# The attention's key and value projections ahead of the last four value panels of the RWKV branch

### What does this kernel compute?

```python
def reference(x, mem, positions, norm_mix, w_in, ...):
    h = x
    hn = rms_norm(h, norm_mix[l])
    proj = hn @ w_in[l]
    q, k, v, p_rwkv, gates = jnp.split(proj, [...], axis=-1)
    q = rope(rms_norm(q.reshape(B, S, ATT_HEADS, ATT_HEAD_DIM), att_q_norm[l]), positions)
    k = rope(rms_norm(k.reshape(B, S, ATT_KV_HEADS, ATT_HEAD_DIM), att_k_norm[l]), positions)
    v = v.reshape(B, S, ATT_KV_HEADS, ATT_HEAD_DIM)
    o_att = window_sink_attention(q, k, v, att_sinks[l]) @ w_att_o[l]
    o_rwkv = rwkv7_time_mix(p_rwkv, rwkv_mu[l], ...) @ w_rwkv_o[l]
    g_att, g_rwkv = jnp.split(jax.nn.sigmoid(gates), 2, axis=-1)
    h = h + (g_att * o_att + g_rwkv * o_rwkv) @ w_mix_out[l]
    h = h + memory_cross_attention(rms_norm(h, norm_cross[l]), rms_norm(mem, norm_mem[l]), ...)
    h = h + swiglu(rms_norm(h, norm_ffn[l]), w_ffn_in[l], w_ffn_out[l])
```

### What does the change do?

The four attention panels (`ak`, `av`) stand ahead of the last four `v` panels in the load order and on TensorE; ScalarE's copies out of their bank come at quarter 51 instead of after `key_roots`. The transposes of the last value group (`turn_tiles(3)`) go from the first attention key panel to a place four pairs of matmuls into the query panels. The order of the PSUM banks (`USES`) follows. Small tensors move into areas that are dead at their time: positions into `lg`, sines and cosines into `X`, `akT` and `avT` into `lw`, `vnat` into `avT`, and two of the softmax into the constants. The ring keeps 7 slots.

```diff
-ORDER = (["lw", "la"] + ["k"] * 4 + ["w2a2"] + ["k"] * 4 + ["v"] * 8 + ["ak"] * 2 + ["av"] * 2
+ORDER = (["lw", "la"] + ["k"] * 4 + ["w2a2"] + ["k"] * 4 + ["v"] * 4 + ["ak"] * 2 + ["av"] * 2 + ["v"] * 4
          + ["aq"] * 8 + ["xg"] * 2 + ["r"] * 8 + ["g2"] + ["gates"] * 32 + ["att_o"] * 8 + ["rwkv_o"] * 8
...
 USES = (["lora", "kv_raw0_0", "kv_raw0_1"] + [f"lora2_{p}" for p in range(PAIRS)]
-        + ["k0", "k1", "kv_raw1_0", "kv_raw1_1", "kv_raw2_0", "kv_raw2_1", "k2", "k3", "v0", "v1", "kv_raw3_0", "kv_raw3_1",
-           "akv", "v2", "v3"]
+        + ["k0", "k1", "kv_raw1_0", "kv_raw1_1", "kv_raw2_0", "kv_raw2_1", "k2", "k3", "akv", "kv_raw3_0", "kv_raw3_1",
+           "v0", "v1", "v2", "v3"]
         + narrow_uses("aq") + ["xg_raw0", "xg_raw1", "r_raw0", "r_raw1", "xg", "r_raw2", "r_raw3", "r0", "g2", "r1"] + narrow_uses("gates") + narrow_uses("att_o") + narrow_uses("rwkv_o")
...
         band = sb("band", 1)
-        posi, posf = sb("posi", P, dt=I32), sb("posf", P)
-        trig = sb("trig", 2, P)
         rs = sb("rs", S)
         lw, lg = sb("lw", 2, S + 1), sb("lg", 2, CH + 1)
+        posi = lg[:, :, :].rearrange("p a b -> p (a b)")[:, 0:P].bitcast(I32)
         kT, vT = sb("kT", PAIRS, S + 1), sb("vT", PAIRS, S + 1)
...
         nrb, nrk, state, wsb, usb, yc = (chain[:, PAIRS * n:PAIRS * n + PAIRS, :] for n in range(3, 9))
-        ln, sm = sb("ln", 4, PAIRS), sb("sm", 4, PAIRS)
-        akT, avT = sb("akT", 2, P), sb("avT", 2, P)
+        ln, sm = (cst[:, n:n + 4 * PAIRS].rearrange("p (a b) -> p a b", a=4) for n in (C_RESET, C_RESET + 4 * PAIRS))
+        akT, avT = (lw[:, :, :].rearrange("p a b -> p (a b)")[:, n * 2 * P:(n + 1) * 2 * P].rearrange("p (a b) -> p a b", a=2)
+                    for n in range(2))
         by_tokens = sb("by_tokens", 2, NC)
         last_rows = sb("last_rows", 1)
-        vnat, oT = sb("vnat", 2, P), qT
+        vnat, oT = avT, qT
...
         ang, turns, red = Xf[:, 0:P], cut(Xf, P, 2 * P, 2), cut(Xf, 3 * P, 2 * P, 2)
+        trig, posf = cut(Xf, 5 * P, 2 * P, 2), Xf[:, 7 * P:8 * P]
         gf = flat(gates[:, :, :])
...
                 elif n == 1:
-                    pool.dma_start(posi[:, :], a["positions"].broadcast_to([P, P])).then_inc(s["pos_in"], 16)
+                    pool.dma_start(posi, a["positions"].broadcast_to([P, P])).then_inc(s["pos_in"], 16)
                 elif n == 2:
...
                 four_tiles(2, j, b)
+            pe.wait_ge(s["hn_ready"], KD)
+            b = use("akv")
+            for j in range(4):
+                project(lambda i: b[:, j * P:(j + 1) * P], late)
             b = raws(3)
...
-            pe.wait_ge(s["hn_ready"], KD)
-            b = use("akv")
-            for j in range(4):
-                project(lambda i: b[:, j * P:(j + 1) * P], late)
-                if j == 0:
-                    turn_tiles(3)
-            all_of(narrow("aq", mine, turn_last=False))
+            queries = narrow("aq", mine, turn_last=False)
+            for _, _ in zip(range(KW // 2), queries):
+                pass
+            turn_tiles(3)
+            all_of(queries)
             def turn_shifted(dst, name, own):
...
+            def keys_and_values():
+
+                panels("av", 2)
+                copy(flat(akT[:, :, :]), bank("akv")[:, 0:2 * P])
+                copy(flat(avT[:, :, :]), bank("akv")[:, 2 * P:4 * P]).then_inc(s["kv_out"], 1)
+                act.wait_ge(s["kv_out"], 1)
+                act.sem_inc(bank_read("akv"), 1)
+
             fourth = lambda n: slice(2 * n, 2 * n + 2)
...
                     kv_raw(q // 16 - 1, 1)
+                if q == 51:
+                    keys_and_values()
                 if q == 19:
...
-            panels("av", 2)
-            copy(flat(akT[:, :, :]), bank("akv")[:, 0:2 * P])
-            copy(flat(avT[:, :, :]), bank("akv")[:, 2 * P:4 * P]).then_inc(s["kv_out"], 1)
-            act.wait_ge(s["kv_out"], 1)
-            act.sem_inc(bank_read("akv"), 1)
             act.wait_ge(s["kv_turned"], 8)
...
             act.wait_ge(s["trig_arg"], 1)
-            go(trig[:, :, :], red, ACT.Sin).then_inc(s["trig_ready"], 1)
+            go(trig, red, ACT.Sin).then_inc(s["trig_ready"], 1)
             fills_before("v_T")
...
             v_.tensor_tensor(last_rows[:, :], stack[:, 31:32], stack[:, 63:64], ADD).then_inc(s["last_rows"], 1)
-            link(v_.tensor_copy(posf[:, :], posi[:, :]))
-            link(v_.tensor_scalar(ang, posf[:, :], freq, None, MUL))
+            link(v_.tensor_copy(posf, posi))
+            link(v_.tensor_scalar(ang, posf, freq, None, MUL))
             v_.tensor_scalar(turns[:, 0, :], ang, 1 / TWO_PI, 0.25, MUL, ADD)
```

### What does the profiler show before the change?

How to read it: one execution, slowest core, us unless ns; L and a number is a source line. 1 busy time by engine, 2 the same in 40 slices (tenths; PEclk the granted TensorE clock), 3 DMA queues, 4 the chain that set the end, 5 groups by cost and what they waited for, 6 DMA issues and landing times.

```text
span 834.0 us, 14354 instructions; the slowest of 8 cores (827.1 to 835.0 us)
## 1 busy us (share of the span) xinstructions
PE 719.9 (86%) x6394; PEld 404.7 (49%) x6394; DVE 237.8 (29%) x360; ACT 177.3 (21%) x294; POOL 47.8 (6%) x46
## 2 busy tenths in 40 slices
PE   5999999999999999998999999997666666666565
PEld 3877879455655555564465786442222212212111
DVE  3749856864413332113710341200000000000000
ACT  4474844032322111021200112210000000000000
POOL 0445321000000000000000000000000000000000
PEclk9999999999899999999999999999999999999999
DMA  8965647998487998999999999999999999999995
GB/s 264 333 197 182 173 156 224 289 333 268 147 275 257 332 347 261 308 339 322 344 344 346 333 336 342 344 344 322 343 342 344 333 339 340 342 344 332 331 347 187
DMA packets 44396, 250.00 MB, mean 300 GB/s; under 512 B 3952, under 2 KB 4080, under 8 KB 17840
## 3 DMA queue, kind: packets, MB, share of 16 engines
q1 hardware_dynamic: 43744, 246.14, 88.7%
q0 software_dynamic: 448, 2.88, 1.1%
q10 hardware_dynamic: 144, 0.08, 0.0%
HBM read 248.83 MB, written 0.26 MB: 299 GB/s over the span
## 4 chain that ended last, share of the span: by engine, by line
PE 58%; DMA 35%; DVE 5%; ACT 1%; issue 1%; SPq 0%; ACTq 0%; DVEq 0%
PE st L492 20%; DMA ring<-in_panels 13%; PE mb L521 7%; PE st L464 6%; DMA MTT<-in_panels 5%; DMA hn<-in_panels 4%; DMA ring<-in_out_panels 4%; DMA vT<-in_out_panels 4%; DMA vecs<-in_panels 4%; PE st L895 4%; PE st L550 2%; PE st L552 2%; PE st L551 2%; PE st L648 2%; PE st L475 2%; DMA hn<-in_x 2%
## 5 line engine op out<-in xcount | busy, mean ns | idle before, releaser
L492 PE MATMUL st<-ring,vecs 128*64 128x512 f32 x344 | 83.3, 611 | 28.8 <-DMA ring<-in_panels 28.3
L1665 DVE TENSOR_TENSOR chain<-st,vecs 128x256 f32<-128x256 f32 x11 | 4.7, 425 | 231.3 <-ACT vecs L1280 231.3
L492 PE MATMUL st<-ring,hn 128*64 128x512 f32 x272 | 69.0, 614 | 0.2 <-issue 0.2
L464 PE MATMUL st<-hn,ring 128*128 128x256 f32 (+1 forms) x288 | 53.7, 346 | 10.3 <-DMA ring<-in_panels 9.6
L492 PEld LDWEIGHTS st<-ring,vecs 128*64 128x64 f32 x344 | 23.0, 139 | 78.0 <-issue 42.3
L970 ACT ACTIVATE by_tokens<-st,rs 128x512 f32<-128x512 f32 x23 | 15.8, 687 | 197.9 <-PE st L492 197.9
L970 ACT ACTIVATE by_tokens<-st 128x512 f32<-128x512 f32 (+1 forms) x34 | 19.8, 583 | 177.9 <-PE st L492 175.0
L464 PEld LDWEIGHTS st<-hn,ring 128*128 128x128 f32 x288 | 46.1, 197 | 18.4 <-DMA ring<-in_panels 9.6
L550 PE MATMUL st<-whi,xhi 128*128 128x512 f32 x128 | 51.3, 401 | 2.3 <-DVE wlo L1334 1.8
L552 PE MATMUL st<-wlo,xhi 128*128 128x512 f32 x128 | 49.9, 390 | 0.0
L551 PE MATMUL st<-whi,xlo 128*128 128x512 f32 x128 | 49.9, 390 | 0.0
(11 more groups left out here) (345 smaller groups left out, 960.8 us busy)
## 6 DMA issues: line engine op xcount, KB each, us to landing
ring<-in_panels SPq DMA_DIRECT2D x133, 1024.0 KB, 14.6
vecs<-in_panels SPq DMA_DIRECT2D x25, 1024.0 KB, 22.0
MTT<-in_panels SPq DMA_DIRECT2D x14, 1024.0 KB, 28.8
kT<-in_panels SPq DMA_DIRECT2D x11, 1024.0 KB, 21.9
vT<-in_panels SPq DMA_DIRECT2D x11, 1024.0 KB, 19.1
hn<-in_panels SPq DMA_DIRECT2D x10, 1024.0 KB, 32.2
ring<-in_out_panels SPq DMA_DIRECT2D x8, 1024.0 KB, 34.4
gates<-in_panels SPq DMA_DIRECT2D x6, 1024.0 KB, 32.9
```

The source lines that it names most:

```text
L464: last = mm(dst(i), w[:, (i * kd + k) * P:(i * kd + k + 1) * P], moving(k), start=k == 0, stop=k == kd - 1)
L492: last = mm(b[halves[k % 2], :], tokens(k), w[:, k % KW * NC:(k % KW + 1) * NC], start=k < 2, stop=k >= kd - 2)
```

### How fast was the old version?

| What | us |
|---|---|
| Time, median of 3 runs | 837.12 (836.69 to 837.54) |
| Profiled execution, its own time | 837.25 |
| Its span on the slowest core, core 1 | 834.0 |
| TensorE matmuls busy | 719.9 (86%) |
| VectorE busy | 237.8 (29%) |
| ScalarE busy | 177.3 (21%) |
| Packets of the panel queue | 88.7% of the 16 DMA engines' span |

### What was predicted before the run?

The prediction took TensorE to bound the kernel, with panel DMA only from 552 us on. A wait of about 5 us plus 0.8 us for the bank, 5.8 us in sum, gave 842.6 us, range 838.6 to 845.6 us.

### What happened to the run time?

Change in run time: +0.94%.

The kernel takes 844.58 us (median of 4 runs, 843.66 to 846.00) against 837.33 us before (4 runs): 7.25 us more, a ratio of 1.0094 with a 95% interval of 1.0079 to 1.0109. It is slower, by about 0.9%.

The account below looks back on a forecast made before the run.

Parts of the forecast that it names:

- the chain is laid bare by about 5 us: After the queries on TensorE: about 15.5 us of matmuls left to cover a 20.6 us chain, a wait of about 5 us.
- 0.8 us for the bank of the attention panels: Bank akv takes the bank of group three's first raw tile, whose copy takes 0.60 us; 0.8 us added.
- sum of 5.8 us: At the end of prep_a: 170.2 against 164.4 us, from the wait of about 5 us and 0.8 us for the bank.
- no further bank is missed by VectorE's later work: VectorE's later position arithmetic and merges also slide, but TensorE misses no further bank; no added time.
- the delay reaches the end almost whole: The DMA tail begins when TensorE frees slots, so the 5.8 us should reach the end almost whole.
- strongest way to the other side: Keys' roots no longer bind, or the fuller ring swallows the delay before 552 us: about 837 us; over 0.2% faster 0.06.
- the fuller ring is worth nothing: Behind the value panels: panel loads have room before 552 us, so the better filled ring gains nothing by itself.

### Why the time rose, and where the prediction was right or wrong

**The main cause.** The time rose by 7.25 us, mainly because TensorE was left idle for 5.07 us and then ran at half its clock. The chain on ScalarE and VectorE that makes the scan's inputs prep_b and prep_a starts when the last value panel is done and takes 20.6 us from there. Before, the attention's key and value panels and the queries followed the value panels on TensorE and hid it. The change took the first 15 us of that cover and put it in front of the last value group, where nothing needed hiding. TensorE then idles 5.1 us on every core, and works on at half its clock. This is shown from both sides. With VectorE's chain made 14.3 us longer in the unchanged kernel, no panel moved, TensorE idled 5.52 us at the same place and the ratio was 1.0091, against 1.0094 for the change. With the new order kept, but four filler steps put ahead of the wait and VectorE's position arithmetic moved into its idle time, the ratio was 1.0008 (0.9992 to 1.0023). The small tensors moved alone gave 1.0008 as well.

**The step "the chain is laid bare by about 5 us" was right.** It put the end of the value panels at 149.6 us and the end of prep_a at 170.2; measured were 150.2 and 170.78, and the wait was 5.07 us. The 149.6 doesn't follow from its own rows: 134.95, 14.3 for the attention panels and 0.8 for the bank make 150.0, so the delay should have been put at 6.2 us and not at 5.8. Measured, TensorE's first matmul behind the wait began 6.4 us later than before (170.89 against 164.47).

**The step "0.8 us for the bank of the attention panels" was right.** TensorE's first matmul of the attention panels waited 0.84 us, until ScalarE's copy from 108.86 to 109.46 us had ended.

**The sum of 5.8 us (about 5 of wait, 0.8 for the bank) left out the clock; this is the term that missed.** The prediction priced the wait by its length alone, and its 842.6 us lay 2.0 us below the measured 844.58. On the profiled core the granted clock was 0.59 between 170 and 176 us, right behind the idle stretch, and 1.0 again from 176; eight matmuls took 1.97 us instead of 1.03. That is the lower of the two levels, 1.2 GHz against 2.4. The Trainium skill, page "TensorE: Matmul & The Clock Gate", section "What's actually happening", says that a gate halves this clock by how busy the array has lately been; the trace agrees at this wait, with 0.59 behind the idle stretch and a full clock once TensorE had worked on to 176 us. With matmuls that nobody reads filling the wait, the clock stayed at 1.0 and VectorE's reciprocal of the attention's norms, near 190 us, came 1.8 us earlier. The later start of 6.4 us and these 1.8 make 8.2 us, against 8.1 us measured at the reciprocal over the eight cores.

**The step "no further bank is missed by VectorE's later work" held, but only behind the wait.** VectorE began its first merge at 179.61 us, straight behind its position arithmetic and without idling, and the scan's third product (ma2), which needs the bank that this merge frees, didn't wait. Once fillers covered the first wait, the same arithmetic held that product for up to 2.15 us (not at all on one core), and the ratio stayed at 1.0035. The first wait had hidden a second one.

**The step "the delay reaches the end almost whole" came true in number, and in part by luck.** With the change the delay was 8.1 us near 190 us, 7.3 us when the DMA-bound tail begins, and 7.25 us in the time. But the prediction meant a delay at the full clock, and wherever the wait was filled, little more than half of the delay reached the end. With the change and the wait filled with matmuls that nobody reads, 6.3 us at the reciprocal (190.5 against 184.1 on average) became the 3.5 us of its ratio, 1.0042. With VectorE's chain made late in the old order and the wait filled, 4.8 us (188.9) became 2.4 (1.0029); with four filler steps of useful work ahead of the wait, 5.0 us (189.1) became 2.9 (1.0035). So the prediction's own mechanism, a delay without the half clock, was worth about 3.5 us and not 5.8. The other half of the 7.25 us came from leaving TensorE idle in the wait, with the half clock behind it. The two errors partly cancelled.

**The strongest way to the other side didn't happen.** ScalarE's roots still bound the unit keys, more than before: VectorE idled 1.33 us for them, where before it had gone on without idling. And the ring gave no time back.

**The step "the fuller ring is worth nothing" was right.** With every wait for VectorE covered and the panels still early, the time was that of before (1.0008, known to about 0.0015), and behind the queries TensorE again waited for a ring panel, 0.5 to 1.5 us on six of the cores. Before, five cores waited there for 0.3 to 1.6 us.

**What stays open.** Filling the wait gained 1.8 and 1.9 us near 190 us in the two orders of panels, but at the end of the slowest core about 4.4 and 5.2 us (ratios 0.0052 and 0.0062 apart). That isn't only the choice of the slowest core: averaged over all eight cores of all runs, the span fell by 3.8 us (839.0 to 835.2) and 3.7 us (837.8 to 834.0). Part of the rest arises between 190 and 400 us. From the reciprocal to VectorE's sum over heads near 400 us, the delay against before shrank by 1.4 us with the change and its wait filled (6.3 to 4.9), but by 0.8 without the filling (8.1 to 7.3). With VectorE's chain made late in the old order it shrank by 2.0 us filled (4.76 to 2.80) and by 0.1 idle (6.66 to 6.53). When the tail begins, these last two kernels are 5.4 us apart (551.6 and 557.0), or 3.3 on the cores without the second fall of the clock that the last section shows. Each of these is one profiled execution of a kernel; why the delay shrinks less when the clock had fallen was not settled.

### What carries over to other kernels?

Before work is moved away from behind a step, ask which chain on the other engines starts at that step, and measure its length against the matmuls that stay to cover it: 20.6 us stood here against 30 us before the change and 15.6 us after it. Loads that arrived earlier gained nothing here, where TensorE and not DMA set the pace. Price an idle stretch of TensorE with the clock that it works at afterwards: here the wait filled with useless matmuls cost 3.5 us, and the idle one 7.25. Then put independent work that is already loaded ahead of the wait and not behind it.

### What did the runs show of the hardware?

A wait of 5 us was followed by matmuls at half the granted clock on all eight cores: in the window from 164 to 176 us the clock was 0.72 to 0.86 with the change, and 1.00 on every core when the wait was filled with matmuls whose result nobody reads. Shorter waits were followed by it on some cores: where only the small tensors had moved, the slowest core waited 2.01 us for a panel, and the eight matmuls behind it took 1.44 us and the next eight alike 1.86 us instead of 1.03. Other short waits were not: the two of 1.6 us in the kernel before left the clock at 1.00. That matmuls without a use made a kernel faster by 0.5 to 0.6% was not expected at that size; 0.2 to 0.3% was.

The clock also fell where TensorE had no idle time. On the slowest core with the change it is at 0.50 from 234 to 238 us, TensorE busy in every window of 2 us around it. Ahead of the fall stand matmuls with few columns, 128x64, 64x64 and eight of 128x1; the eight of 128x64 take 1.97 us instead of 1.08:

```profile
230.91 1.05 PE L624 MATMUL st<-last_rows,by_tokens 128*128 128x1 f32 x8
231.83 1.08 PE L675 MATMUL st<-lg,ring 128*128 128x64 f32 x8
232.84 1.89 PE L739 MATMUL mb<-cst,vT 64*64 64x64 f32 x32
234.66 1.97 PE L675 MATMUL st<-lg,ring 128*128 128x64 f32 x8
```

The same stretch from the line at 231.83 on took 5.2 us on a core without the fall and 8.3 us here. It came at this place on one core of eight before, on one with the change, on two with the change and the wait filled, on two with only the small tensors moved and on three with the late chain; the other three kernels had none. It isn't what the change cost: on the seven cores without it the tail began at 554.8 us on average, against 547.8 on the seven of the kernel before, 7.0 us later.
